# Four of five tiles' attention moved into the expert stage of a two-layer trunk step

## The chip, the cores and the metric

One core of one Trainium2 chip runs the whole program. The metric is device time in microseconds (us); the kernel before took 4471.31 us, the median of three runs (4464.34 to 4503.39). The core's engines are TensorE (PE in the profile, PEld its weight loads), VectorE (DVE), ScalarE (ACT), GpSimd (POOL) and SyncE (SP); every engine runs its own list of instructions in order, and semaphores tie the lists together.

## What is computed

Two layers over 640 tokens of 1024 values: 512 latent tokens and 128 prompt tokens, each group with its own modulation vectors. Cut to what matters (`l` is the layer; `m` comes from a conditioning vector through `ada_w`):

```python
shift1, scale1, gate1, shift2, scale2, gate2 = split(silu(cvec) @ ada_w[l] + ada_b[l])
h = rms_norm(x, norm1_g[l]) * (1 + scale1) + shift1
gla_in, conv_in, aq, ak, av = split(h @ w_in[l])
o_gla = two_way_gated_linear_attention(gla_in)        # columns 0:256 of the mix
u = silu(group_layer_norm(dwconv(conv_in)))           # columns 256:512
q, k = rope(rms_norm(aq)), rope(rms_norm(ak))         # 8 heads of 64, 2 key heads
o_att = softmax(q @ [cached_k, k].T / 8) @ [cached_v, v]   # columns 512:1024
x = x + gate1 * (concat(o_gla, u, o_att) @ w_out[l])
h2 = rms_norm(x, norm2_g[l]) * (1 + scale2) + shift2
# experts: for each token and each of 8 heads
qry = h2 @ wq                                         # 128 values a head
s1, s2 = qry[:64] @ keys1.T, qry[64:] @ keys2.T       # 128 scores each
idx, sc = the 16 best of 16 x 16 sums of the 16 best of s1 and of s2
w = softmax(sc) * gelu(h2 @ peer_u[idx].T)            # 16 gathered rows of 1024
x = x + gate2 * sum(w * peer_v[idx])                  # 16 gathered rows of 1024
```

Latent tokens see 640 keys (128 cached ones and their own 512), prompt tokens their own 128.

## The kernel before, in words

The tokens are five tiles of 128 (`NT`): tiles 0 to 3 latent, tile 4 prompt. `x` stays on the chip (`X`), and nearly everything else lies in one large array, the arena (`A`), whose regions are used again from stage to stage. Each engine's program is written out by hand, in blocks for SP, POOL, PE, ACT and DVE, and each has one function per stage, called for layer 0 and then layer 1: `project`, `attention`, `gla`, `out_project`, `peer` (the expert stage). At three points of a layer all engines but SP meet at a barrier (`phase_end`); one stands between `attention` and `gla`.

*Attention* is a loop of 40 steps, one for each tile and head (`STEPS`). In a round PE makes the scores of step i (`scores`), transposes the probabilities of step i-2 (`transposes`, 128 columns at a time), and multiplies them with the values of step i-3 (`values`); DVE takes the maximum (L1334), ACT the exponential with the bias of that maximum and the sum (L1046), and DVE and ACT in turns copy the transposed probabilities (L1343, L1054). After each tile the sum's reciprocal is applied and the result transposed into `MIX`. In fixed rounds of the same loop DVE and ACT prepare the decays of the gated linear attention: four of them, each with four parts on DVE (`decay`: L1362, the scan L1365, L1368 and L1370 or L1373, and L1377 or L1379), exponentials on ACT, and three products (`decayed`: L1385, L1387, L1389), by the tables `DECAY_AT`, `EXP_AT`, `PRODUCT_AT`. In layer 0 every third round from round 2 also computes a chunk of 256 modulation columns from `ada_w` (`mod_chunk`, 64 matmul instructions with `cond_silu` in the trace), seven of them here; SP loads their slabs in two buffers and stores the rows to DRAM. `keep_busy` is a set of matmuls on constants whose result nobody reads.

*out_project* multiplies the mix with `w_out` in two halves of 512 rows per tile (`mix(t, half)`, eight matmuls of 512 columns each), DVE applies the gate and adds into `X`, and the first tile is normed for the experts (`normed`, `tile_transposes`), with the first queries (`query`, eight matmuls of 128 columns) and key scores (`key_scores`) in between.

*peer* takes 40 heads (8 of each tile). POOL issues gathers (indirect DMAs of 128 rows of 4 KB) in turns, row k of U for head g+1 (L536) and row k of V for head g (L544), into two rings of `RING` = 8 slots. DVE takes a dot product of every U row with the tile's normed values (L1506); ACT makes 64x64 diagonals of the weights (L1219), and PE multiplies two V rows at a time with them (eight matmuls of the program, 16 instructions in the trace, 64x512) and sums into PSUM over a whole tile. The list for head g also holds, on PE, the query and the key scores of head g+3; on DVE, behind dot 7, the whole choice of the rows of head g+2 (`route`, L1451 to L1496); on ACT the exponentials for the gate. At a tile's end ACT copies the sum out of PSUM (L1227 and L1229), with PE adding the two halves of the lanes in between, and the next tile's 48 matmul instructions of transposes and queries follow. POOL waits for a slot by `u_free` and `v_free`.

The listing below holds the functions that the change touches, and what calls them.

## Time and profile before

| what | before |
|---|---|
| runs | 4464.34, 4471.31, 4503.39 us, median 4471.31 |
| span of the profiled execution | 4460.4 us (10.9 under the median) |
| busy over the span | PE 66%, DVE 62%, POOL 61%, ACT 22% |
| attention, layer 0 (first maximum to the barrier) | 264.4 to 411.8 |
| attention, layer 1 | 2472.0 to 2599.0 |
| gla, layers 0 and 1 | to 493.4 and to 2675.9 |
| out_project, to the first gather | to 582.5 and to 2764.6 |
| expert stage | to about 2259 and to about 4441 |
| rate of transfers in the expert stage | 403 to 409 GB/s in nearly all fortieths of the span |

The profile shows one execution. Its windows view gives for a stretch the busy time of PE, PEld, DVE, ACT and POOL with the number of instructions, the granted clock of TensorE as a share of full speed, the busy share of the DMA engines, and GB/s. The timeline lists instructions one after the other (equal ones that follow each other are one row, with x and their number): start, duration, engine, line, what is written and read, shapes, and in brackets how long the engine was idle before and what released it. A matmul of the program on f32 data is two instructions in the trace.

### The profile page before, as it was taken

The page shows a single profiled execution, that of the slowest core. Times are in us where ns is not written, and L with a number is a line of the kernel's source. Part 1 is how long each engine was busy: PE and PEld are TensorE (multiplying, and loading weights), DVE is VectorE, ACT ScalarE, POOL GpSimd, SP SyncE. Part 2 cuts the span into 40 slices and gives each one's busy share as a digit, 9 for nine tenths or more (in the row PEclk, how much of TensorE's full clock was granted, in tenths as well). Part 3 has the DMA queues.
Part 4 walks back from the last instruction along what each step waited for, and adds up shares of the span by engine and source line. Part 5 has one row for each costly group of instructions (what it writes and reads, how often), then busy time and mean ns, then how long its engine had stood idle before and what let it go on. Part 6 is the DMA issues. An engine that isn't in the chain of part 4 may idle for free.

```text
span 4460.4 us, 50088 instructions
## 1 busy us (share of the span) xinstructions
PE 2962.0 (66%) x17386; PEld 1272.4 (29%) x17386; DVE 2771.3 (62%) x6333; ACT 968.2 (22%) x2391; POOL 2706.9 (61%) x2762
## 2 busy tenths in 40 slices
PE   7999845656566656665579987466655656665665
PEld 4567521211221211221135663112212212222211
DVE  2526376677677677667526454776776776776673
ACT  2133112122122122222121431121221222222221
POOL 3800047777777777777739001677777777777775
PEclk9998878787877887788789978778788777878778
DMA  6642269999999999999941113999999999999998
GB/s 219 197 134 70 86 256 409 409 409 407 404 408 404 406 404 406 405 406 405 403 139 39 39 31 113 374 409 409 404 408 408 403 406 405 401 408 406 406 403 345
DMA packets 471181, 1450.20 MB, mean 325 GB/s; under 512 B 54165, under 2 KB 131345, under 8 KB 470801
## 3 DMA queue, kind: packets, MB, share of 16 engines
q0 software_dynamic: 368640, 1342.34, 76.0%
q1 hardware_dynamic: 102290, 104.66, 7.3%
q8 instruction: 140, 2.29, 0.2%
q14 instruction: 111, 0.91, 0.1%
HBM read 1443.62 MB, written 3.21 MB: 324 GB/s over the span
## 4 chain that ended last, share of the span: by engine, by line
PE 24%; DMA 22%; DVE 18%; issue 17%; POOL 15%; DVEq 1%; ACT 1%; SPq 1%; POOLq 0%; ACTq 0%
PE ps L561 23%; DMA arena<-in_peer_u,expert_rows 12%; DMA arena<-in_peer_v,expert_rows 10%; DVE arena L1506 8%; POOL arena L536 8%; POOL arena L544 8%; DVE arena L1454 1%; DVE top_indices L1453 1%; DVE arena L1485 1%; DVE arena L1488 1%; DVE chosen_pair L1490 1%; DVE top_values L1456 1%; DVE best_positions L1453 0%; DMA arena<-in_ada_w 0%; DVE top_indices L1458 0%
## 5 line engine op out<-in xcount | busy, mean ns | idle before, releaser
L561 PE MATMUL ps<-arena 64*64 64x512 f32 (+5 forms) x14768 | 2730.3, 679 | 1407.3 <-issue 1170.4
L1506 DVE CUSTOM_DVE_ANT_0 arena<-arena,ps 128x1024 f32<-128x1024 f32 x1280 | 1526.4, 1218 | 890.9 <-DMA arena<-in_peer_u,expert_rows 888.7
L561 PEld LDWEIGHTS ps<-arena 64*64 64x64 f32 (+2 forms) x14768 | 1117.3, 177 | 3005.8 <-issue 2893.7
L536 POOL DMA_INDIRECT arena<-in_peer_u,expert_rows x1280 | 1222.1, 955 | 682.8 <-issue 322.9
L544 POOL DMA_INDIRECT arena<-in_peer_v,expert_rows x1280 | 1211.3, 946 | 412.2 <-issue 353.3
L1219 ACT ACTIVATE arena<-constants,expert_weight 128x64 f32<-128x64 f32 x1280 | 380.3, 339 | 1383.6 <-PE ps L561 1359.9
L522 POOL MEMSET arena<- 128x4224 f32 x2 | 7.2, 3618 | 346.1 <-ACTq L257 346.1
L1334 DVE TENSOR_REDUCE score_max<-ps 128x1 f32<-128x640 f32 (+1 forms) x80 | 57.3, 716 | 205.3 <-PE ps L561 205.0
L515 POOL TENSOR_SCALAR arena<-arena,vec_columns 128x512 f32<-128x512 f32 x120 | 153.4, 1289 | 10.2 <-issue 10.2
L1146 ACT ACTIVATE arena<-ps 128x256 f32<-128x256 f32 x80 | 30.7, 384 | 478.7 <-PE ps L561 465.2
L1159 ACT ACTIVATE expert_gelu<-expert_act 128x16 f32<-128x16 f32 x80 | 17.3, 216 | 445.1 <-DVE expert_act L1506 445.1
L1506 DVE DVE_READ_ACCUMULATOR2_ANT expert_act<- 128x1 f32 x1280 | 104.9, 82 | 0.0
L518 POOL TENSOR_TENSOR arena<-arena 128x640 f32<-128x640 f32 x60 | 97.5, 1626 | 8.8 <-issue 0.2
L1154 ACT ACT_TABLE_LOAD x78 | 100.1, 1283 | 1.4
L1159 ACT ACT_TABLE_LOAD x76 | 97.5, 1283 | 1.3
L525 POOL MEMSET arena<- 128x2048 f32 x2 | 3.6, 1806 | 148.9 <-DVEq L257 148.9
L561 PE MATMUL ps<-arena,constants 1*2 1x128 f32 (+3 forms) x404 | 76.9, 417 | 13.4 <-ACT arena L1227 11.6
L1306 DVE SCALAR_TENSOR_TENSOR arena<-arena,vec_columns 128x512 f32<-128x512 f32 x120 | 82.3, 760 | 0.1
L1524 DVE TENSOR_TENSOR arena<-ps,arena 128x1024 f32<-128x1024 f32 x10 | 12.2, 1225 | 111.8 <-PE ps L561 111.8
L1046 ACT ACTIVATE arena<-ps,score_neg_max 128x640 f32<-128x640 f32 (+1 forms) x80 | 56.7, 709 | 108.3 <-DVE score_neg_max L1335 105.1
L1139 ACT ACTIVATE arena<-ps 128x128 f32<-128x128 f32 x80 | 22.1, 277 | 255.3 <-PE ps L561 245.3
L1028 ACT ACTIVATE arena<-ps 128x640 f32<-128x640 f32 (+1 forms) x32 | 22.5, 703 | 210.7 <-PE ps L561 210.7
(165 smaller groups left out, 1832.3 us busy)
## 6 DMA issues: line engine op xcount, KB each, us to landing
arena<-in_ada_w SPq DMA_DIRECT2D x40, 1024.0 KB
arena<-in_peer_u,expert_rows POOLq DMA_INDIRECT x1280, 10.6
arena<-in_peer_v,expert_rows POOLq DMA_INDIRECT x1280
arena<-in_w_in SPq DMA_DIRECT2D x32, 512.0 KB, 4.0
arena<-in_ada_w SPq DMA_DIRECT2D x4, 2048.0 KB, 18.5
arena<-in_w_out SPq DMA_DIRECT2D x4, 2048.0 KB, 8.3
arena<-in_peer_wq SPq DMA_DIRECT2D x2, 4096.0 KB, 18.4
peer_modulation<-modulation_rows SPq DMA_DIRECT2D x4, 1536.0 KB, 11.3
```

The costliest lines, as they stand in the source:

```text
L515: pool.tensor_scalar(CV[:, 0, o:o + n], src, w, None, ALU.mult)
L518: pool.tensor_tensor(CX[:, 0, :], CX[:, 0, :], CV[:, 0, :], ALU.add)
L536: pool.indirect_dma_start(UR[:, k % RING, :], None, u_rows, bass.IndirectOffsetOnAxis(ap=rows[:, g % LIVE, k:k + 1], axis=0))\
L544: pool.indirect_dma_start(VR[:, k % RING, :], None, v_rows, bass.IndirectOffsetOnAxis(ap=rows[:, g % LIVE, k:k + 1], axis=0))\
L561: return pe.matmul(out, lhsT, rhs, start=start, stop=stop)
L1046: act.activation(PR[:, i % 2, 0:nk], pair(i % 2)[:, 0:nk], ACT.Exp, bias=nmax[:, i % 4:i % 4 + 1], scale=0.125, accum_out=psum_p[:, t % 2, ...
L1154: act.activation(gexp[:, g % LIVE, :], centred[:, :], ACT.Exp, accum_out=gsum[:, g % LIVE:g % LIVE + 1]).then_inc(S["exp_done"], 1)
L1159: act.activation(gelu_h[:, :], act_h[:, :], ACT.Gelu).then_inc(S["gelu_done"], 1)
L1219: act.activation(DG[:, k % DIAGS, :], eye2, ACT.Copy, scale=w_h[:, k:k + 1])\
L1306: st.do(stt(dst, src, w, dst, ALU.mult, ALU.add))
L1334: st.link(dve.reduce_max(smax[:, i % 4:i % 4 + 1], pair(i % 2)[:, 0:keys_of(t)[1]], AX.X))
L1506: dve.tensor_tensor_reduce(out=UR[:, k % RING, :], in0=UR[:, k % RING, :], in1=pair(1), scale=1.0, scalar=0.0, op0=ALU.mult, op1=ALU.add, ...
```

## The change

Attention in its own stage is cut to tile 0 and six heads of tile 1 (`STEPS`, 14 steps; the loop keeps 42 rounds, so that the tables and the seven chunks keep their places). The other 34 steps (`LSTEPS`) run in the expert stage, one in each of its first 34 heads. There PE makes the scores ahead of the pair of V rows 6 (`late_scores`), DVE takes the maximum ahead of dot 8 of its next head, ACT the exponential at row 10, DVE makes a diagonal of the reciprocal sum ahead of dot 11 (`late_share`), PE turns and scales the probabilities with that diagonal ahead of row 12 (`late_turn`, in place of a transpose), ACT copies them at 14, and PE multiplies with the values at the start of the next head (`late_values`). The second half of the mix of tile t+1 is done in heads 2 and 3 of tile t (`late_mix`, `late_residual`), with squares and root after it.

What these steps read has to live through the expert stage: queries, keys, values, and one half of `w_out`. So the rings of gathered rows have 6 slots, the normed tile has one buffer and no longer two, and the modulation rows are held for one group of tokens at a time: the prompt's come in the course of the expert stage (SP's `peer`), its first gate for out_project into `GATEP`. The routing on DVE is cut into four parts that stand between dots. The `keep_busy` in round 11 goes, and one of six matmuls at the end of attention comes.

```diff
 WRING = 3
-RING = 8
...
+        AQ = at3(33536, 4, NTOK)
+        KTD = at3(36096, 2, 768)
...
+        MIXA = A[:, 32512:33536].rearrange("p (s j n) -> p s j n", s=2, j=4)
...
+        GATEP = at(0, D)
...
+        VR = at3(6144, RING, D)
...
+        H2 = at(26624, D)
...
+        LATE = PSF[:, 3456:4096]
...
-        STEPS = [(t, h) for t in range(NT) for h in range(8)]
+        AHEAD = 6
+        STEPS = [(0, h) for h in range(8)] + [(1, h) for h in range(AHEAD)]
         NS = len(STEPS)
...
+        ROUNDS = 42
+        LSTEPS = [(1 + (AHEAD + g) // 8, (AHEAD + g) % 8) for g in range(8 * (NT - 1) - AHEAD)]
+        NL = len(LSTEPS)
...
+                load_rows(l, 1, GATEP.unsqueeze(1), 2, 1, "gatep_in")
...
+                sp.wait_ge(S["bx_done"], 2 * (NT - 1) * l + 6)
+                load_rows(l, 1, GATE1.unsqueeze(1), 2, 1, "gatep_in")
+                sp.wait_ge(S["h2_copied"], NT * l + NT - 1)
+                sp.wait_ge(S["h2t_ps"], 2 * (NT * l + NT - 1))
+                load_rows(l, 1, MOD2[:, 0:2, :], 3, 2, "modp_in")
+                sp.dma_start(H2, norm2_g[l:l + 1, :].to_broadcast([P, D])).then_inc(S["gain2_in"], 16)
+                sp.wait_ge(S["y_ready"], NT * l + NT - 1)
+                load_rows(l, 1, MOD2[:, 2:3, :], 5, 1, "gate2p_in")
...
+                    m = n * TOPK + k
+                    if m >= RING:
+                        pool.wait_ge(S["u_free"], m + 1 - RING)
...
-                for i in range(NS + 4):
-                    if i == 11:
-                        if l == 0:
-                            pe.wait_ge(S["m_row_done"], WIDE + IN_PROJECT + 3)
-                        keep_busy(7, 4)
+                for i in range(ROUNDS):
                     if i < NS:
                         scores(i)
...
+                    if ended(i, 4) is not None:
+                        out_transposes(ended(i, 4), i)
+                pe.wait_ge(S["ex_done"], 4 * l + 3)
+                keep_busy(6, 6)
...
+                    last = half == 1 or t > 0
                     for k in range(4):
...
-                for t in (0, 1):
-                    mix(t, 0)
-                    mix(t, 1)
+                mix(0, 0)
+                mix(0, 1)
+                mix(1, 0)
...
+                def late_turn(g):
+                    t, h = LSTEPS[g]
+                    pe.wait_ge(S["bp_ready"], NL * l + g + 1)
+                    pe.wait_ge(S["bd_ready"], NL * l + g + 1)
+                    of = LATE if t < NT_S else PS[:, 7, 0:P]
+                    for s in range(keys_of(t)[1] // P):
+                        m = mm(of[:, P * s:P * s + P], LPR[:, P * s:P * s + P], LDG)
+                    m.then_inc(S["bt_ps"], 1)
...
+                        if k == 0:
+                            if 0 < g <= NL:
+                                late_values(g - 1)
+                            if g + 3 < T:
                                 query(l, g + 3)
-                            if k == 6:
+                        if k == 2:
+                            if late_half(g):
+                                late_mix(g)
+                            if g + 3 < T:
                                 key_scores(l, g + 3)
-                        pe.wait_ge(v_in[k % RING], n * 32 + 16 * (k // RING + 1))
-                        pe.wait_ge(v_in[k % RING + 1], n * 32 + 16 * (k // RING + 1))
-                        pe.wait_ge(S["diag_ready"], n * TOPK + k + 2)
+                        if k == 4 and h == HEADS - 4 and t + 1 < NT:
+                            pe.wait_ge(S["bo_out"], NL * l + min(g, NL))
+                            pe.wait_ge(S["bm_read"], 2 * (NT - 1) * l + late_halves(g))
+                            tile_transposes(l, t + 1)
+                        if k == 6 and g < NL:
+                            late_scores(g)
+                        if k == 12 and g < NL:
+                            late_turn(g)
...
+                        if k == 2 and 0 < g <= NL:
+                            late_out(g - 1)
+                        if k == 2 and g + 3 < T:
+                            query_out(l, g + 3)
+                        if k == 4:
+                            if g + 3 < T:
                                 scores_out(l, g + 3)
-                            if k == 13:
-                                gate_exp(l, g + 3)
+                            if h == HEADS - 4 and t + 1 < NT:
+                                tile_out(l, t + 1)
+                        if k == 5 and g + 2 < T:
+                            gate_exp(l, g + 2)
+                        if k == 8 and late_half(g) and h == 3:
+                            act.wait_ge(S["bx_done"], 2 * (NT - 1) * l + 2 * (t + 1))
+                            square(l, t + 1, TMP)
+                        if k == 10 and g < NL:
+                            late_exp(g)
+                        if k == 12 and late_half(g) and h == 3:
+                            deviation(l, t + 1)
+                        if k == 14 and g < NL:
+                            late_evacuate(g)
                         if n * TOPK + k >= DIAGS:
                             act.wait_ge(S["v_free"], n * TOPK + k + 1 - DIAGS)
...
+            def route_first(l, g):
+                dve.wait_ge(S["sc_now"], T * l + g + 1)
+                top16(top_v[:, 0, :], top_i[:, 0, :], SCC[:, 0, :], SC2[:, 0, :])
+            def route_second(l, g):
+                top16(top_v[:, 1, :], top_i[:, 1, :], SCC[:, 1, :], SC2[:, 1, :])
                 dve.drain().then_inc(S["sc_taken"], 1)
...
+            def late_max(l, g):
+                nk = keys_of(LSTEPS[g][0])[1]
+                of = LATE if nk == NTOK else PS[:, 7, 0:P]
+                dve.wait_ge(S["bs_ps"], NL * l + g + 1)
+                st.link(dve.reduce_max(bmax[:, 0:1], of, AX.X))
+                ts(bnmax[:, 0:1], bmax[:, 0:1], -0.125, None, ALU.mult).then_inc(S["bn_ready"], 1)
+            def late_share(l, g):
+                dve.wait_ge(S["bp_ready"], NL * l + g + 1)
+                st.link(dve.reciprocal(brec[:, 0:1], bsum[:, 0:1]))
+                ts(LDG, ident, brec[:, 0:1], None, ALU.mult).then_inc(S["bd_ready"], 1)
+            def late_residual(l, g):
+                t, hf = late_half(g)
+                c = slice(512 * hf, 512 * hf + 512)
+                dve.wait_ge(S["bm_ps"], 2 * (NT - 1) * l + late_halves(g))
+                if t == NT_S:
+                    dve.wait_ge(S["gatep_in"], 32 * (l + 1))
+                tt(TMP[:, c], PS[:, 7, :], GATE1[:, c], ALU.mult).then_inc(S["bm_read"], 1)
+                dve.wait_ge(S["bm_read"], 2 * (NT - 1) * l + late_halves(g))
+                tt(X[:, t, c], X[:, t, c], TMP[:, c], ALU.add).then_inc(S["bx_done"], 1)
             def head_dots(l, g):
                 n = T * l + g
...
-                    if k == 8 and g + 2 < T:
-                        route(l, g + 2)
-                    dve.wait_ge(u_in[k % RING], n * 32 + 16 * (k // RING + 1))
-                    dve.tensor_tensor_reduce(out=UR[:, k % RING, :], in0=UR[:, k % RING, :], in1=pair(1),
+                    if k == 1 and 2 <= g + 1 < T:
+                        route_rows(l, g + 1)
+                    if k == 4 and late_half(g - 1):
+                        late_residual(l, g - 1)
+                    if k == 8 and 0 <= g - 1 < NL:
+                        late_max(l, g - 1)
+                    if k == 9 and late_half(g - 1) and (g - 1) % HEADS == 3:
+                        mean_square(l, g // HEADS + 1)
+                    if k == 10 and g + 2 < T:
+                        route_first(l, g + 2)
+                    if k == 11 and 0 <= g - 1 < NL:
+                        late_share(l, g - 1)
+                    if k == 12 and g + 2 < T:
+                        route_second(l, g + 2)
+                    if k == 14 and g + 2 < T:
+                        route_pairs(l, g + 2)
...
-                    if h == 1 and t + 1 < NT:
-                        normed(l, t + 1)
                     if h == 2 and t:
                         residual(l, t - 1)
+                    if h == 4 and t + 1 < NT:
+                        if t + 1 == NT_S:
+                            dve.wait_ge(S["modp_in"], 16 * (l + 1))
+                            dve.wait_ge(S["gain2_in"], 16 * (2 * l + 2))
+                            scale_gain(H2)
+                        inverse_root(l, t + 1)
+                        normed(l, t + 1)
```

Three places of the lists. First PE in out_project, layer 0: `L561` (before) and `L614` (after) are the line of the matmul helper, 128x512 rows belong to the mix, 128x128 to queries, 128x256 to key scores. Before:

```order
L561 MATMUL ps<-arena 128x512 [waits res_read]
L561 MATMUL ps<-arena 128x512 x7
L561 MATMUL ps<-arena 128x256 [waits q_ready]
L561 MATMUL ps<-arena 128x512 x8
L561 MATMUL ps<-arena 128x512 [waits res_read]
L561 MATMUL ps<-arena 128x512 x7
L561 MATMUL ps<-arena 128x128 [waits sc_now,q_ready]
L561 MATMUL ps<-arena 128x128 x7
L561 MATMUL ps<-arena 128x512 x8
```

and of the change:

```order
L614 MATMUL ps<-arena 128x512 [waits res_read]
L614 MATMUL ps<-arena 128x512 x7
L614 MATMUL ps<-arena 128x256 [waits q_ready]
L614 MATMUL ps<-arena 128x512 [waits res_read]
L614 MATMUL ps<-arena 128x512 x7
L614 MATMUL ps<-arena 128x128 [waits sc_now,q_ready]
L614 MATMUL ps<-arena 128x128 x7
```

Between two rows that wait for `res_read` there stand eight matmuls of the mix and no longer sixteen.

Second, PE in the expert stage from one head to the next (64x512 rows are pairs of V rows, with the waits for their two slots). Before:

```order
L561 MATMUL ps<-arena 64x512 [waits diag_ready,v_in5,v_in4]
L561 MATMUL ps<-arena 64x512 x7
L561 MATMUL ps<-arena 64x512 [waits diag_ready,v_in7,v_in6]
L561 MATMUL ps<-arena 64x512 x7
L561 MATMUL ps<-arena 128x128 [waits sc_now,q_ready]
L561 MATMUL ps<-arena 128x128 x7
L561 MATMUL ps<-arena 64x512 [waits diag_ready,v_in1,v_in0]
L561 MATMUL ps<-arena 64x512 x7
```

and of the change:

```order
L614 MATMUL ps<-arena 128x128 [waits bd_ready,bp_ready]
L614 MATMUL ps<-arena 128x128 x4
L614 MATMUL ps<-arena 64x512 [waits diag_ready,v_in1,v_in0]
L614 MATMUL ps<-arena 64x512 x7
L614 MATMUL ps<-arena 64x512 [waits diag_ready,v_in3,v_in2]
L614 MATMUL ps<-arena 64x512 x7
L614 MATMUL ps<-arena 64x128 [waits bt_out]
L614 MATMUL ps<-arena 64x128 x4
L614 MATMUL ps<-arena 128x128 [waits sc_now,q_ready]
L614 MATMUL ps<-arena 128x128 x7
L614 MATMUL ps<-arena 64x512 [waits diag_ready,v_in5,v_in4]
L614 MATMUL ps<-arena 64x512 x7
```

The turning, with its waits for ACT (`bp_ready`) and DVE (`bd_ready`), stands two pairs ahead of a head's end, and the values, with their wait for ACT's copy (`bt_out`), ahead of the next head's query.

Third, DVE's dots in the expert stage (`L1506` before, `L1684` after). Before, 26 rows of routing stood between the dots of slots 7 and 0; these are the first and the last of them:

```order
L1506 ISA arena,expert_act<-arena,ps 128x1024 [waits u_in7]
L1506 ISA expert_act 128x1
L1451 MAX top_values<-arena 128x8 [waits sc_now]
L1453 MAX_INDEX top_indices<-top_values,arena 128x8
...
L1492 SCALAR_TENSOR_TENSOR chosen_expert<-chosen_pair 128x16
L1496 TENSOR_SCALAR expert_rows<-chosen_expert 128x16
L1506 ISA arena,expert_act<-arena,ps 128x1024 [waits u_in0]
```

and of the change, from dot 7 to dot 10:

```order
L1642 TENSOR_REDUCE late_score_max<-ps 128x1 [waits bs_ps]
L1643 TENSOR_SCALAR late_score_neg_max<-late_score_max 128x1 [waits dve_step]
L1684 ISA arena,expert_act<-arena,ps 128x1024 [waits u_in0]
L1684 ISA expert_act 128x1
L1684 ISA arena,expert_act<-arena,ps 128x1024 [waits u_in1]
L1684 ISA expert_act 128x1
L1578 MAX top_values<-arena 128x8 [waits sc_now]
L1580 MAX_INDEX top_indices<-top_values,arena 128x8
L1581 MATCH_REPLACE arena<-top_values,arena 128x128
L1583 MAX top_values<-arena 128x8
L1585 MAX_INDEX top_indices<-top_values,arena 128x8
L1684 ISA arena,expert_act<-arena,ps 128x1024 [waits u_in2]
```

A part of the routing is five rows here, and the maximum of a step of attention, with its wait for PE (`bs_ps`), stands among the dots.

## Rows read from the trace of the kernel before

**Rows 1.** The page's first line.

```profile
span 4460.4 us, 50088 instructions
```

**Rows 2.** Windows view: stretch, length, then PE, PEld, DVE, ACT, POOL, clock, DMA, GB/s.

```profile
264.00:412.00 148.00, 140.33 (x1212) 104.82 (x1211) 74.67 (x142) 66.73 (x139) 0.20 (x1) 0.97 0.35 115
...
583.00:2259.00 1676.00, 978.05 (x5804) 324.64 (x5804) 1145.28 (x2747) 333.20 (x923) 1214.78 (x1280) 0.79 1.01 401
...
2472.00:2599.00 127.00, 122.76 (x706) 91.44 (x705) 74.65 (x142) 64.86 (x132) 0.04 (x1) 0.96 0.10 34
```

**Rows 3.** Timeline of PE, attention of layer 0.

```profile
278.21 1.96 PE L561 MATMUL ps<-arena,cond_silu 128*32 128x128 f32 x64
...
289.82 1.96 PE L561 MATMUL ps<-arena,cond_silu 128*32 128x128 f32 x64 [1.30 <-DMA arena<-in_ada_b]
...
310.76 3.65 PE L561 MATMUL ps<-constants 128*128 128x512 f32 x8
```

**Rows 4.** Timeline, attention of layer 1: DVE at step 14, POOL at the barrier.

```profile
2522.36 0.82 DVE L1334 TENSOR_REDUCE score_max<-ps 128x1 f32<-128x640 f32 x1 [1.29 <-PE ps L561]
...
2598.96 3.62 POOL L522 MEMSET arena<- 128x4224 f32 x1 [146.78 <-ACTq L257]
```

**Rows 5.** Lines view of DVE, 2472 to 2599: busy us, mean ns, idle before.

```profile
L1365 DVE TENSOR_TENSOR_SCAN arena<-constants,arena 128x640 f32<-128x640 f32 x4 | 5.9, 1481 | 0.0
...
L1385 DVE SCALAR_TENSOR_TENSOR arena<-arena 128x640 f32<-128x640 f32 x4 | 3.3, 816 | 0.0
...
L1370 DVE TENSOR_TENSOR arena<-arena 128x640 f32<-128x640 f32 x2 | 1.6, 818 | 0.0
...
L1377 DVE COPY arena<-arena 128x640 f32<-128x640 f32 x2 | 1.0, 482 | 0.0
```

**Rows 6.** Timeline of PE, out_project and start of the experts, layer 1.

```profile
2712.27 47.54 PE L561 MATMUL ps<-arena 128*128 128x128 f32 x132 [0.69 <-ACT arena L1164]
2761.20 2.05 PE L561 MATMUL ps<-arena 128*128 128x128 f32 x16 [1.39 <-DVE arena L1524]
2765.47 0.70 PE L561 MATMUL ps<-arena 128*128 128x256 f32 x2 [2.21 <-ACT arena L1139]
```

**Rows 7.** Timeline of POOL, start of the expert stage, layer 1.

```profile
2798.44 0.94 POOL L536 DMA_INDIRECT arena<-in_peer_u,expert_rows  x1 [10.04 <-DVE expert_act L1506]
```

**Rows 8.** Gathers: POOL's waits, the instruction and its landing, 1000 to 2100; then 620 to 640.

```profile
POOL arena L536 <- DVE expert_act L1506: 55.5, 74, 2.4
...
L536 POOL DMA_INDIRECT arena<-in_peer_u,expert_rows x425: 935/941/1737, 1000.9 to 2098.7; - x142
...
DMA to landing us min/median/max: 9.4/10.6/11.5
...
GB/s 352 352 344 360 393 262 311 320 295 344 320 369 361 352 410 426 385 401 369 393 426 410 418 418 410 426 410 426 418 410 426 401 418 426 410 393 410 418 426 401
DMA packets 2119, 7.71 MB, mean 385 GB/s; under 512 B 237, under 2 KB 237, under 8 KB 2119
...
DMA to landing us min/median/max: 6.4/6.4/6.4
```

**Rows 9.** Timelines, expert stage of layer 0: PE's pairs, and a tile's turn.

```profile
921.82 3.69 PE L561 MATMUL ps<-arena 64*64 64x512 f32 x16 [3.88 <-issue]
...
1025.08 1.95 PE L561 MATMUL ps<-arena 64*64 64x512 f32 x16 [1.71 <-issue]
...
954.57 1.02 ACT L1227 ACTIVATE arena<-ps 128x1024 f32<-128x1024 f32 x1 [1.90 <-PE ps L561]
...
958.71 6.01 PE L561 MATMUL ps<-arena 128*128 128x128 f32 x48 [1.12 <-ACT arena L1229]
```

**Rows 10.** Timeline of DVE, first and last instruction of one routing.

```profile
848.46 0.30 DVE L1451 MAX8 top_values<-arena 128x8 f32<-128x128 f32 x1 [0.30 <-ACT arena L1146]
...
858.82 0.17 DVE L1496 TENSOR_SCALAR expert_rows<-chosen_expert 128x16 uint32<-128x16 f32 x1
```

**Rows 11.** Timeline of PE, scores of one step in attention of layer 1.

```profile
2542.66 1.34 PE L561 MATMUL ps<-arena 64*128 64x512 f32 x4
```

More of the change, by code:

```diff
@@ L30 @@
 WRING = 3
-RING = 8
+RING = 6
 DIAGS = 4
@@ new lines, in build @@
+        w_v = at3(7168, KT, 384)
+        LA = at3(10240, 4, NTOK)
+        win = [at3(12800 + 1024 * i, KT, P) for i in range(WRING)]
+        vec_rows = A[0:R_END, 15872:16000]
+        CK = at(16000, P)
+        SQ = at(16128, NTOK)
+        SD = at(16768, NTOK)
+        RT = at(17408, N_SAMPLE)
+        KC = at(17920, P)
+        KOUT = at(18048, P)
+        GA = A[0:32, 18176:18816]
+        UPW = N_SAMPLE + N_PROMPT + 4 * PAD
+        UP = at3(18816, 2, UPW)
+        CG = at3(20480, 2, NTOK)
@@ new lines, in build @@
+        CV = at3(21760, 2, NTOK)
+        AK = at(23040, NTOK)
+        GK = at3(23680, 2, NTOK)
+        GQ = at3(24960, 2, NTOK)
+        GG = at3(26240, 2, NTOK)
+        CX = at3(27520, 2, NTOK)
+        PRT = at3(5120, 2, NTOK)
+        OTOK = at(6400, 512)
+        PR = at3(31104, 2, NTOK)
+        LZ = at3(12928, 4, NTOK)
+        KK = LZ
+        KD = [at(15488 + NTOK * i, NTOK) for i in range(4)]
+        QD = at3(20480, 4, NTOK)
+        KKT = A[:, 0:2560].rearrange("p (i t f) -> p i t f", i=4, t=NT)
@@ L303, in build, with ended, late_vals, late_half @@
         NU = len(UNITS)
-        STEPS = [(t, h) for t in range(NT) for h in range(8)]
+        AHEAD = 6
+        STEPS = [(0, h) for h in range(8)] + [(1, h) for h in range(AHEAD)]
         NS = len(STEPS)
+        LAST_OF = {0: 7, 1: NS - 1}
+        HEADS_OF = {0: 8, 1: AHEAD}
+        ROUNDS = 42
+        LSTEPS = [(1 + (AHEAD + g) // 8, (AHEAD + g) % 8) for g in range(8 * (NT - 1) - AHEAD)]
+        NL = len(LSTEPS)
+        def ended(i, lag):
+            for t, last in LAST_OF.items():
+                if i == last + lag:
+                    return t
+            return None
+        def late_vals(t):
+            return [CVAL] + [VT[:, s, 256:384] for s in range(NT_S)] if t < NT_S else [VT[:, NT_S, 256:384]]
+        def late_half(g):
+            t, h = g // HEADS, g % HEADS
+            return (t + 1, h - 2) if 0 <= g < T and h in (2, 3) and t + 1 < NT else None
+        def late_halves(g):
+            return len([x for x in range(g + 1) if late_half(x)])
         def keys_of(t):
@@ L868, in mix @@
                 def mix(t, half):
-                    if t >= 2 and half == 0:
+                    if t >= 2:
                         pe.wait_ge(S["res_read"], NT * l + t - 1)
@@ L1071, in attention @@
                 act.wait_ge(S["z_ready"], 4 * (l + 1))
-                for i in range(NS + 5):
+                for i in range(ROUNDS):
                     if i == 2:
@@ L1249, in start, with scale_gain @@
                 dve.memset(eps_c[:, :], EPS)
-            def scale_gain(mod, gain):
-                for g in GROUPS:
-                    st.do(stt(mod[:, 1, g, :], mod[:, 1, g, :], 1.0, gain, ALU.add, ALU.mult))
-                st.after(st.n)
+            def scale_gain(gain):
+                st.link(stt(MOD2[:, 1, :], MOD2[:, 1, :], 1.0, gain, ALU.add, ALU.mult))
             def project(l):
@@ L1389, in decayed @@
                         st.do(tt(KK[:, i, :], GK[:, hp, :], KK[:, i, :], ALU.mult))
-                for i in range(NS + 3):
+                for i in range(ROUNDS):
                     if i < NS:
@@ L1399, in attention @@
                         decayed(*part_at(i, PRODUCT_AT, 3))
-                    if i >= 10 and i % 8 == 2:
-                        normalise((i - 10) // 8)
+                    if ended(i, 3) is not None:
+                        normalise(ended(i, 3))
             def gla(l):
```

340 lines of the change are left out of this document (178 added, 162 removed).

## The prediction

> **What bounds the kernel now.** I read the page first, for the span [rows 1], then the busy time by stretches [rows 2], then a timeline of each stretch that the change touches. In [rows 2] the reader is to compare two kinds of stretch. In the expert stretch (583 to 2259) the DMA share stands at 1.01 and 401 GB/s, while PE is busy for 978 us of 1676, DVE for 1145 and POOL for 1215: the transfers set the end. In the attention stretch (2472 to 2599) the DMA share is 0.10 and PE is busy 122.76 of 127: TensorE sets the end, and the transfers lie idle. So the same PE work costs its full time in the one and nothing in the other, as long as it fits into what is idle there.
>
> **The change, part by part.** The sums stand against the profiled execution's span of 4460.4 us [rows 1]; the median of the three runs, 4471.3, lies 10.9 above it, which I add at the end.
>
> *Attention, layer 0: -47 (-40 to -52).* Left are 14 of 40 steps, seven modulation chunks, and the decays on DVE and ACT. The chunks now set the pace: two of them start 11.61 us apart, and the second waited for its slab [rows 3]. The seventh starts at 278.21 + 6 x 11.61 = 347.9 and ends 2.3 later; ACT takes its rows (to about 352) before it goes on with the exponentials of decay 1. Behind these come, at the durations of [rows 5], the three products of decay 1 (3 x 0.82 = 2.5), the four parts of decay 3 (4.0), two more groups of products (5.0) and a us of passing: 364.5, against 411.80 where the stretch ends [rows 2]. If the chunks come a us later each it is -40; if their slabs come earlier, -52.
>
> *Attention, layer 1: -53 (-45 to -58).* No chunks here. The fourteenth step's maximum stood at 2522.36 [rows 4]; the eight constant matmuls that go were 3.65 us on PE [rows 3], so 2518.7, and after its copy 2520.4. Then DVE has the scan and the rest of the decays: 3.3 x 4 + 5.9 + 1.6 x 3 + 1.0 = 24.9 in all ([rows 5], whose four rows stand for nine groups), less 0.8 done before; it ends at 2544.5, and with the last exponential at 2546, against 2598.96, where POOL passes the barrier [rows 4]. The constant matmuls that are new at the stage's end lie beside that exponential.
>
> *out_project: -28 per layer, -56.* 132 instructions, two for each of the program's 66 matmuls, took 47.54 us [rows 6]; less two queries (2.05) and two key scores (0.70), 42.0 for 48 matmuls of 512 columns, 0.876 each. Of the 32 that go, 24 stand in this row and 8 just before it. PE runs without a pause here, so all of it is on the path. The gatherings also waited for the squares of tiles 1 to 4, and now for tile 0's alone: 1.5 each for one such ACT pass (1.02, the pass over 1024 columns in [rows 9], and half a us to pass it on), -3.
>
> *Expert start-up: -10 (0 to -20).* POOL stood still for 10.04 us before a gather early in the stage [rows 7], as long as a whole routing on DVE, which took 10.4 us in one piece [rows 10]. Cut in four, with dots between, half of that goes: -5 per layer. The rings of 6 fill sooner, so I don't take all of it.
>
> *More bytes: +13 (0 to +13).* Five rows of 0.52 MB per layer (gate, two of modulation, a gain, the second gate) move into the expert stage: 2.6 MB at 405 GB/s, 6.5 us per layer, where the DMA is full. SP's queue issues them between waits and holds nothing else there that anyone waits for.
>
> *Work moved into the expert stage: 0 for DVE and ACT, +10 (0 to +80) for PE.* 34 heads of 40 now hold a step of attention. DVE has 1676 - 1145 = 531 us free [rows 2]; a maximum of at most 0.82 and a scaling (under 0.48, the smaller copy in [rows 5]) with two small ones are 1.6 x 34 = 54. A head takes 41.4 us: 424 pairs of gathers from 1000.9 to 2098.7, 2.589 each [rows 8], by 16. PE's work in it at the full clock: eight pairs of V rows (1.95 [rows 9]), a query 2.05 and key scores 0.70 [rows 6], late scores 1.34 [rows 11], turning and values 1.3 each (five matmuls, 5/8 of a query), and 0.7 of mixing (32 x 0.876 over 40 heads): 23. At the lower clock (3.69 a pair [rows 9], so 1.89 times as long): 43.4. Before, it was 34.7 there. But PE is not held at the lower clock: the granted clock is 0.79 over the stretch and 0.96 in the attention stretch, where PE was busy throughout [rows 2].
>
> *The rings.* Six slots of V rows last 6 x 2.59 = 15.5 us. A row lands 10.6 us after its issue where the queue is full, and 6.4 where it was short [rows 8]; it waits for its partner (2.6) and is used in 2 to 3.7. At 6.4 that makes 11 to 12.7, at 10.6 all of the 15.5; so rows will be under way for less long than now, and PE may be 3 to 4.5 us late before POOL waits for it. A head's change costs PE 1.3 + 2.05 before its first pair, twice that at the lower clock; a half of the mixing 3.5 (4 x 0.876); a tile's turn 4.1 with its ACT pass (954.57 to 958.71), and 6 of transposes which now come later in the head [rows 9]. So the slack is used up once or twice a tile, a us or so each: +10 over both layers. A U row is held for its landing and a dot only, and DVE's longest piece falls from 10.4 to about 4: ten us of slack and more. POOL waited for DVE 74 times, 55.5 us, in 1100 us [rows 8], and the DMA share stayed full.
>
> Every gather's own row says one thing more: 935, 941 and 1737 ns at least, median and most [rows 8], over 425 that ran beside each kind of DVE instruction. The Trainium skill (SBUF — State Buffer, section "SBUF: two separate sides") states that a DVE instruction in a two-port mode, or with two SBUF inputs against a GpSimd instruction that reads SBUF, has a shared port pair for its whole length, and that GpSimd then cannot write the descriptors of the DMAs it issues. By it the 34 scalings and 8 additions into X would hold POOL up for at most 23 us a layer (an estimate from the rows of 0.48 and 0.82), +46 in all, 4371. The median stands 6 ns above the least, so the sum goes by that row, with 0.
>
> **Sum.** -47 - 53 - 56 - 3 - 10 + 13 + 10 = -146: span 4314, and with the 10.9 a median of **4325**.
>
> **Rivals.**
> - *The ring of 6 is too short wherever heads change* (0.20). For it: 3 to 4.5 us of slack against 3.4 to 6 of lag, in each head and not twice a tile. Against: PE catches up within the head. One us lost in each of 80 heads, in place of the allowance's 10: 4395.
> - *Slower: twelve rows can't keep the DMA engines full* (0.07), all through the expert stage. Where landing took 6.4 us, five gathers were under way (two issued every 2.59), and the rate was 385 GB/s; at 10.6, eight, it was 405. If rows that are landed and not yet used leave fewer than five, the rate falls below that. It costs more than the change saves from 156 / 80, some 2 us a head: 43.4 us, 386 GB/s. At 369 GB/s, as several fortieths of the window with the short queue show [rows 8], a head takes 45.5: 4315 + 328 = 4643. Against it: twelve slots hold eight under way and four landed, and U rows are held for little more than a dot.
> - *PE is the bound at the lower clock* (0.09): 43.4 us a head, 2.0 more in 68 heads, +136 in place of the 10: 4451. Against it: the clock rises where PE does more.
> - *The attention stage keeps its length* (0.04): the loop still has 42 rounds; if DVE's and ACT's decays set their pace, the other terms are left: 4471 - 46 = 4425. Against it: DVE is busy 74.65 of 127 [rows 2].
>
> **How the numbers follow.** The forecast has 0.60; its own range, with the ends that can fall together, is 4285 to 4350. With the first rival it is 0.80, so the range goes on to 4395 and a margin: **4285 to 4405**. A measurement of this kernel tells about 1% (45 us) from no change. Faster: the forecast, the first rival and the last, which lies at that edge, 0.84; within 1%: PE at the lower clock, 0.09; slower: 0.07.
>
> **What would show it.** Right: attention stretches of about 100 and 75 us; PE's row in out_project near 26 (24 matmuls fewer); in the expert stretch 405 GB/s and 41.4 us a head, POOL's waits for PE rare and under 4 us. Wrong: POOL waiting for PE in every head (first rival); the steady rate under 390 GB/s with landings under 6 us (second); PE busy 0.95 of the stretch at a granted clock near 0.5 (third); DVE without idle time in the attention stretch at its old length (fourth).

## The result, and the profile after

The changed kernel takes **4265.4 us** (median of four runs, 4260.06 to 4268.16); its time is 0.9539 of the kernel before, 95% interval 0.9502 to 0.9577. The forecast was 4325, with 4285 to 4405 as its range: the direction was right, but the forecast lacked more than a quarter of the gain, and the time lies outside the range. Some executions of the kernel before, and of those built on it, take 40 to 45 us longer in attention and gla of layer 0, and the ratios count them, so a ratio can be off by up to 0.7% and small differences are read from the expert stages' own times.

The page of the changed kernel's profile: span, busy time, and GB/s in 40 slices of the span.

```profile
span 4262.7 us, 50565 instructions
...
PE 2935.2 (69%) x17564; PEld 1294.4 (30%) x17564; DVE 2786.3 (65%) x6443; ACT 999.3 (23%) x2477; POOL 2695.7 (63%) x2762
...
GB/s 217 210 124 79 144 408 413 419 401 418 419 408 419 417 406 419 419 410 419 414 128 42 21 96 229 419 417 405 418 417 409 418 417 409 415 418 418 393 419 340
```

The span is 197.7 us shorter than that of [rows 1]. The surprise stands in the last line: the expert stage now moves up to 419 GB/s in a slice, where no slice of the kernel before had more than 409. The windows view of the changed kernel (columns as in [rows 2]) has the two expert stages and attention of layer 1:

```profile
512.00:2159.00 1647.00, 1061.86 (x6352) 391.02 (x6356) 1183.97 (x2870) 381.93 (x1044) 1210.20 (x1279) 0.81 1.01 410
...
2365.00:2440.00 75.00, 69.30 (x317) 51.15 (x315) 27.45 (x49) 32.29 (x55) 0.00 (x0) 0.81 0.08 29
...
2595.00:4245.00 1650.00, 1051.69 (x6356) 393.63 (x6360) 1185.65 (x2870) 382.02 (x1044) 1211.04 (x1280) 0.83 1.01 410
```

The expert stretch holds more work on PE and DVE than [rows 2] had and is shorter, at the same DMA share of 1.01. Attention has a granted clock of 0.81 in the stretch shown, where it was 0.96.

By stages, each from its first event to the next stage's (first maximum, barrier, first and last gather):

| stage | before | after | difference | forecast |
|---|---|---|---|---|
| attention, layer 0 | 147.4 | 104.8 | -42.7 | -47 |
| attention, layer 1 | 126.9 | 87.5 | -39.4 | -53 |
| gla, both layers | 158.5 | 162.1 | +3.6 | 0 |
| out_project, both layers | 177.8 | 118.5 | -59.3 | -59 |
| expert stage, layer 0 | 1676.2 | 1647.4 | -28.9 | +6.5 |
| expert stage, layer 1 | 1676.2 | 1650.0 | -26.2 | +6.5 |
| the rest | | | -4.8 | 0 |

A row of PE's timeline in out_project of layer 1 answers to [rows 6]: 84 instructions (two for each matmul) where there were 132, 26.93 us where there were 47.54.

```profile
2564.71 26.93 PE L614 MATMUL ps<-arena 128*128 128x128 f32 x84 [0.69 <-ACT arena L1268]
```

So out_project did what was forecast, attention gave less, and the two expert stages, which I had expected to grow by 13 us, shrank by 55.

### The profile page after: what moved, and what is told of

Read it like the earlier page. It is cut to its first block, busy times and chain, and to the rows that moved or that the text cites. A ratio compares the mean times of both kernels' runs of the same rounds, so it can differ in the third digit from the quotient of the medians.

```text
span 4262.7 us, 50565 instructions
## 1 busy us (share of the span) xinstructions
PE 2935.2 (69%) x17564; PEld 1294.4 (30%) x17564; DVE 2786.3 (65%) x6443; ACT 999.3 (23%) x2477; POOL 2695.7 (63%) x2762
## 4 chain that ended last, share of the span: by engine, by line
PE 29%; DMA 22%; POOL 21%; issue 18%; DVE 7%; ACT 2%; SPq 1%; POOLq 0%; DVEq 0%; ACTq 0%
PE ps L614 29%; DMA arena<-in_peer_v,expert_rows 11%; POOL arena L588 10%; POOL arena L597 10%; DMA arena<-in_peer_u,expert_rows 10%; DVE arena L1684 3%; DMA arena<-in_ada_b 1%; DMA arena<-in_ada_w 0%; ACT L1258 0%; DVE arena L1538 0%; ACT arena L1355 0%; ACT arena L1357 0%; PE ps L898 0%; SPq L489 0%; DVE arena L1581 0%
## 5 line engine op out<-in xcount | busy, mean ns | idle before, releaser
L614 PE MATMUL ps<-arena 64*64 64x512 f32 (+6 forms) x15160 | 2716.0, 645 | 1210.8 <-issue 985.7
L1684 DVE CUSTOM_DVE_ANT_0 arena<-arena,ps 128x1024 f32<-128x1024 f32 x1280 | 1543.3, 1217 | 719.6 <-DMA arena<-in_peer_u,expert_rows 705.1
L614 PEld LDWEIGHTS ps<-arena 64*64 64x64 f32 (+3 forms) x15160 | 1155.5, 173 | 2763.2 <-issue 2664.9
L1460 DVE TENSOR_REDUCE score_max<-ps 128x1 f32<-128x640 f32 x28 | 23.1, 825 | 164.2 <-PE ps L614 164.2
L1684 DVE DVE_READ_ACCUMULATOR2_ANT expert_act<- 128x1 f32 x1280 | 105.4, 82 | 0.0
L1309 ACT ACTIVATE arena<-ps 128x640 f32<-128x640 f32 (+1 forms) x52 | 29.8, 573 | 306.4 <-PE ps L614 306.4
L614 PE MATMUL ps<-arena,constants 1*2 1x128 f32 (+3 forms) x404 | 78.2, 428 | 13.4 <-ACT arena L1355 11.6
L1133 ACT ACTIVATE arena<-ps 128x640 f32<-128x640 f32 (+1 forms) x32 | 22.5, 703 | 209.1 <-PE ps L614 209.1
L614 PE MATMUL ps<-arena,cond_silu 128*32 128x128 f32 x1536 | 53.4, 296 | 21.9 <-issue 14.1
```

The costliest lines, as they stand in the source:

```text
L614: return pe.matmul(out, lhsT, rhs, start=start, stop=stop)
L1309: act.activation(LPRT[:, 0:nk], of, ACT.Copy).then_inc(S["bt_out"], 1)
L1684: dve.tensor_tensor_reduce(out=UR[:, m % RING, :], in0=UR[:, m % RING, :], in1=pair(1), scale=1.0, scalar=0.0, op0=ALU.mult, op1=ALU.add, ...
```

## The experiments

**First question: who made the expert stage faster?** Two theories stood at first: A, POOL's issuing sets the pace, and the routing in one piece had held it up (the 55.5 us of [rows 8]); B, the shorter rings let the transfers go faster. Two parts of the change, the cut routing and the shorter rings, were put on the kernel before, each by itself, and the routing was put back into one piece in the changed kernel.

*Routing in four parts, on the kernel before:*

```diff
-                    if k == 8 and g + 2 < T:
-                        route(l, g + 2)
+                    if k == 1 and 2 <= g + 1 < T:
+                        route_rows(l, g + 1)
+                    if k == 10 and g + 2 < T:
+                        route_first(l, g + 2)
...
```

> The kernel before (rings of 8, all attention in its own stage) with the routing cut into the change's four parts, at the change's places between the dots, and the gate's exponential where the change has it; nothing else. Theory A (POOL's issuing sets the pace of the expert stage: 32 gathers of 1.245 us are 39.8 us a head, and the whole routing on DVE made POOL wait 2.1 us a head for slots of U): POOL's waits for DVE over 0.3 us go, a head takes 39.9 to 40.6 us in place of 41.4, the rate rises from 405 to 415 GB/s or more, 4360 to 4415 us. Theory B (the shorter ring does it: with fewer rows under way the DMA engines serve them faster): rings of 8, so landings stay near 10.6 us, a head near 41.4 us, 4460 to 4475 us.

Measured: ratio 0.994 (0.9894 to 0.9985); expert stages of 1667.2 and 1668.7 us. POOL's waits in 1000 to 2100 of this kernel (line, what it waited for, us in total, times, longest), and the landing of its gathers:

```profile
POOL arena L544 <- PE ps L561: 56.8, 79, 2.1
POOL arena L536 <- DVE expert_act L1522: 31.7, 104, 0.3
...
DMA to landing us min/median/max: 11.8/14.1/15.5
```

The long waits for DVE are gone, as A said, and nothing came of it but 8 us a stage at the start: rows now take 14.1 us to land in place of 10.6, PE gets its V rows late, and POOL waits for PE. The transfers were the bound, at 406 GB/s. A falls as the cause; B's landings near 10.6 us were not met either, but its 41.4 us a head were.

*Rings of 6, on the kernel before:*

```diff
-RING = 8
+RING = 6
...
```

> The kernel before with rings of 6 in place of 8 and nothing else; the routing stays in one piece. Theory A: the two slots that go take 2 x 2.6 = 5.2 us of cover from the routing's 10.4 us, so POOL waits 5 to 7 us a head for DVE in place of 2.1: 44 to 46.5 us a head, 4680 to 4870 us. Theory B: fewer rows under way, landing near 8 us, 418 GB/s, 40.3 to 40.6 us a head: 4390 to 4415 us.

Measured: ratio 1.0238 (1.017 to 1.0307), 1733.5 and 1731.5 us a stage. POOL's waits of this kernel, 1000 to 2100:

```profile
POOL arena L536 <- DVE expert_act L1508: 82.8, 57, 4.5
POOL arena L544 <- PE ps L561: 19.4, 38, 3.3
```

B's gain is not there; the waits behind the routing grow from 2.4 us at most to 4.5, though not as far as A had it (42.8 us a head, not 44 to 46.5).

*The routing in one piece again, in the changed kernel:*

```diff
-                    if k == 1 and 2 <= g + 1 < T:
-                        route_rows(l, g + 1)
+                    if k == 8 and g + 2 < T:
+                        route(l, g + 2)
...
```

> The changed kernel with the routing in one piece again, ahead of dot 8, and nothing else undone (one drain of DVE stands where the routing's own had stood). Theory A: with rings of 6 POOL waits 5 to 7 us a head for DVE: 44 to 46.5 us a head, 4540 to 4740 us. Theory B: the ring is still short, so a head stays at 40.3 to 40.6 us: 4255 to 4280 us.

Measured: 4432.69 us, ratio to the kernel before 0.9869 (0.9814 to 0.9924), stages of 1731.8 and 1738.4, which lies between the two theories and fits neither. So in the changed kernel the parts are worth 86 us a stage. On the kernel before they are worth 8 with rings of 8, and 57 with rings of 6, as the next run shows beside the last one.

*Parts and rings of 6 together, on the kernel before* (both edits above), in case each needs the other:

> The kernel before with the routing in four parts and rings of 6: two parts of the change together, without any late attention. Theory F (both are needed: fewer rows under way let the DMA engines go faster than 405 GB/s, and the parts keep POOL from waiting for DVE with so short a ring): landing 6 to 9 us, 40.2 to 40.7 us a head, 413 GB/s or more, 4375 to 4405 us. Rival D (something else of the change, its layout or the work in the heads, raised the rate): 41.4 us a head or more, 4440 to 4470 us.

Measured: ratio 1.0009 (0.9961 to 1.0057), 1676.7 and 1674.6 us a stage, and this landing:

```profile
DMA to landing us min/median/max: 6.6/9.0/10.5
```

Rows land sooner, since fewer are under way, and the rate stays at 404 GB/s. Against the parts alone the shorter ring costs 8 us a stage. Two more runs, both with the four parts: 8 slots of which POOL uses 6 at a time (its edit follows), and rings of 7:

```diff
+UNDERWAY = 6
-                    if n * TOPK + k >= RING:
-                        pool.wait_ge(S["u_free"], n * TOPK + k + 1 - RING)
+                    if n * TOPK + k >= UNDERWAY:
+                        pool.wait_ge(S["u_free"], n * TOPK + k + 1 - UNDERWAY)
...
```

> The kernel before with the routing in four parts and its 8 slots, at their old addresses, but POOL issues a gather only when all but five of that ring's earlier rows are used, so that at most six are under way or held, as with rings of 6. Theory F: as with rings of 6, 40.2 to 40.7 us a head, 4375 to 4405 us. Rival E (it is the fewer addresses written, not the fewer rows under way): 41.4 us a head, 4440 to 4470 us. Rival D: the same as E.

> The kernel before with the routing in four parts and rings of 7. Theory F: between the two, landing 9 to 12 us, 40.4 to 41.3 us a head, 4390 to 4440 us; if the rate depends on rows under way it falls smoothly from 6 to 8. Rival D: 41.4 us, 4440 to 4460 us.

Measured: 0.9955 (0.9912 to 0.9997) with 8 slots and 6 in use, 0.9946 (0.9901 to 0.9992) with rings of 7; no stage under 1671 us, so neither gains anything on the parts alone (1667.2 and 1668.7). Theory F falls too: the number of rows under way did not set the rate anywhere between six and eight. What was left were things that the change moves without naming them. One is where a ring slot starts. The arena comes after all other tensors, and one of those (24,576 bytes of each partition) has gone and four small ones have come; in the compiled programs the arena starts at byte 78208 of a partition before and at 53760 after. The first is 128 bytes past a multiple of 256, and so is each slot of 4096 bytes. By these two numbers the four small tensors take 128 bytes, and it is they that changed the start, since 24,576 is itself a multiple of 256.

*128 unused bytes ahead of the arena*, in the kernel with the four parts (to a multiple of 256), in the changed kernel (away from it), in the kernel before; and 256 in the changed kernel:

```diff
+        sb("pad", [P, 32])
         A = sb("arena", [P, 37680])
```

> The kernel before with the routing in four parts (rings of 8), and a tensor of 32 numbers (128 bytes) that nobody uses ahead of the arena, so that every ring slot starts at a multiple of 256 bytes; before, all slots start 128 bytes past one, and in the changed kernel, where other tensors ahead of the arena have gone, at a multiple. Theory J (the start of the row in SBUF sets the rate: 405 GB/s against 418): 40.1 to 40.6 us a head, 413 GB/s or more, 4350 to 4385 us. Rival K (something else of the changed kernel raised the rate): 41.4 us a head, as without the shift, 4440 to 4455 us.

> The changed kernel with the same unused 128 bytes ahead of the arena, which put its ring slots 128 bytes past a multiple of 256; nothing else. Theory J: 41.3 to 41.6 us a head, 405 GB/s, 4315 to 4340 us. Rival K: no change, 4258 to 4272 us.

> The kernel before with the 128 bytes and nothing else; the routing in one piece, rings of 8. Theory J: rows land sooner, so the slots cover most of the routing's 10.4 us; 40.2 to 40.9 us a head, 4375 to 4420 us. If POOL's waits for DVE stay as they are and only now cost time: 41 to 41.5 us a head, 4430 to 4460 us. Rival K: 4455 to 4470 us.

> The changed kernel with 256 unused bytes ahead of the arena: its slots start at a multiple of 256 that is no multiple of 512. Theory J with 256 bytes as the step: no change, 4258 to 4272 us. Theory J with 512 as the step: as with 128 bytes, 4315 to 4340 us.

| kernel | slots start at a multiple of 256 | ratio (95%) | expert stages, us |
|---|---|---|---|
| before | no | 1 | 1676.2, 1676.2 |
| before, shifted | yes | 0.9801 (0.9732 to 0.9870) | 1638.0, 1636.3 |
| four parts | no | 0.9940 (0.9894 to 0.9985) | 1667.2, 1668.7 |
| four parts, shifted | yes | 0.9814 (0.9735 to 0.9893) | 1626.8, 1626.3 |
| changed | yes | 0.9539 (0.9502 to 0.9577) | 1647.4, 1650.0 |
| changed, shifted by 128 | no | 0.9715 (0.9646 to 0.9784) | 1690.9, 1687.0 |
| changed, shifted by 256 | yes | 0.9532 (0.9465 to 0.9600) | 1646.4, 1652.8 |

The windows view, 1000 to 2100, of the kernel before with the shift, then of the changed kernel with the shift by 128 (POOL's number in brackets counts gathers):

```profile
1000.00:2100.00 1100.00, 672.85 (x4004) 225.21 (x4004) 781.86 (x1888) 231.83 (x637) 824.30 (x870) 0.80 1.02 415
```

```profile
1000.00:2100.00 1100.00, 705.94 (x4128) 256.96 (x4128) 777.36 (x1895) 251.38 (x687) 793.25 (x837) 0.80 1.02 403
```

Theory J is shown in both directions: 128 bytes that nobody uses make the kernel before 75 us faster and the changed one 83 us slower (4348.27 against 4265.4, 8 more than the theory's expectation), and 256 bytes do nothing. The DMA share is 1.02 in both windows; it cannot tell 403 GB/s from 415.

The packets, one of 4096 bytes for each row, show where the time goes. The gathers' DMA queue in the same window (packets, MB, and the time its packets took as a share of 16 engines' span), first of the kernel before, then of the same with the shift:

```profile
q0 software_dynamic: 122286, 445.29, 102.0%
```

```profile
q0 software_dynamic: 124952, 454.99, 101.9%
```

At the same share more packets pass: one takes 143.5 ns on the mean and not 146.8, with the small ones counted. By the trace's records of the 4096-byte packets alone, 99% take 159 ns or less after the shift; before it 44% do, and nearly all of the others take 160 to 172. All kernels of this record with slots off a multiple of 256 look like the unshifted one (39 to 56% at 159 ns or less), all with slots at one like the shifted one (97% and more). The engines that read the slots are not what changed: a dot of DVE takes 1.22 us at either start.

The Trainium skill (DMA: Bandwidth & Descriptors, section "How a descriptor splits into AXI transactions") states that a transaction of up to 256 bytes has to start at a multiple of 256, and that a descriptor that starts elsewhere also fetches bytes that it does not use and spends beats on them. For a row of 4096 bytes that starts 128 past, an estimate from this rule is 132 beats for 128, 3.1% more. Here it is the start of the bytes written that moved, so the runs do not show this rule to be the reason. They agree with it in the step (256, and not 512; 128 past is the only other start that was tried) and nearly in the mean: the stages with four parts differ by 2.5%. Packet by packet they do not agree: 44% pay nothing and others up to 8%. At the new start the transfers are still the bound: 4096 packets of 159 ns on 16 engines make some 40.7 us a head (an estimate from these records, which overlap a little, as a share of 1.02 says), the four parts run at 40.5, and POOL's own 32 x 1.245 = 39.8 lies just below.

**Second question: why did attention of layer 1 give 39 us and not 53?** PE's timeline of the changed kernel, round 11 of the loop:

```profile
2407.75 2.50 PE L614 MATMUL ps<-arena 128*128 128x64 f32 x14
2412.79 1.30 PE L754 MATMUL ps<-constants,arena 128*128 128x128 f32 x5 [2.54 <-ACT arena L1157]
```

and the windows ahead of that and behind it:

```profile
2370.00:2408.00 38.00, 37.21 (x190) 25.68 (x191) 13.56 (x25) 20.26 (x37) 0.00 (x0) 1.00 0.16 58
2408.00:2438.00 30.00, 26.59 (x112) 22.71 (x112) 11.92 (x22) 11.05 (x17) 0.00 (x0) 0.56 0.00 1
```

PE waits 2.54 us for ACT, and for the rest of the stage the granted clock is near its lower level; five transposes take 1.30 us that took 0.77. In the kernel before the eight constant matmul instructions stood at just this place (3.65 us, in layer 0 those of [rows 3]). Put back:

```diff
                 for i in range(ROUNDS):
+                    if i == 11:
+                        if l == 0:
+                            pe.wait_ge(S["m_row_done"], WIDE + IN_PROJECT + 3)
+                        keep_busy(7, 4)
```

> The changed kernel with the eight constant matmul instructions put back into round 11 of the attention loop, where TensorE waits for ScalarE's long logarithm; the ones at the stage's end stay too. Theory C (without them TensorE idles 2.5 us there, and the granted clock goes to its lower level for the rest of the stage, which is why attention in layer 1 took 87.5 us and not 75): the clock of the stretch stays near 1.00, layer 1's attention takes 73 to 80 us, layer 0's 98 to 104, 4245 to 4258 us. Rival (the clock there costs nothing, since DVE and ACT set the end): 3.65 us a layer are added, 4268 to 4275 us.

Measured: 4256.83 us, ratio to the kernel before 0.9466 (0.9418 to 0.9513). The same place in this kernel, PE's timeline and the window behind it:

```profile
2400.71 3.65 PE L614 MATMUL ps<-constants 128*128 128x512 f32 x8
...
2405.56 0.77 PE L754 MATMUL ps<-constants,arena 128*128 128x128 f32 x5
```

```profile
2400.00:2424.00 24.00, 19.05 (x120) 14.33 (x119) 15.65 (x27) 13.02 (x21) 0.00 (x0) 0.92 0.00 1
```

Attention of layer 1 takes 77.6 us, 10 less, near the forecast 75. It is 77.6 in both profiles that have the constants, and 86.9 to 87.5 in the four of the changed kernel and its variants without them. The clock behind the constants is 0.92, not quite the expected 1.00. Layer 0's stays at 104.6, just over the expected 98 to 104, although the clock of its last 28 us rose from 0.58 to 0.73; TensorE does not set the end there, which fits the forecast's chunks and decays. The rival, that 3.65 us are only added, falls.

**Third question: what is left above POOL's own pace?** POOL's waits in the changed kernel, 1000 to 2100:

```profile
POOL arena L597 <- PE ps L614: 42.7, 62, 4.3
POOL arena L588 <- DVE expert_act L1684: 27.2, 89, 0.3
```

V slots are short, U slots are not. The same twelve slots, 5 for U and 7 for V, with the constants of the last experiment kept:

```diff
-RING = 6
+URING, VRING = 5, 7
...
```

> The changed kernel with the constant matmuls put back in round 11 and the same twelve slots split 5 for U and 7 for V. Theory G (what is left above POOL's own 39.8 us a head are POOL's waits for V slots, 43.7 us in 1100, mostly where tiles change): they fall under 20 us in 1100, 39.9 to 40.3 us a head on the mean, 4215 to 4245 us. Rival H (a U ring of 5 is too short: a row takes 8 us to land, 1.2 to be used, and DVE's pieces between dots take up to 4, against 5 x 2.5 = 12.5): POOL waits for DVE as it now waits for PE, 4256 to 4300 us.

Measured: **4237.53 us**, ratio to the kernel before 0.944 (0.9367 to 0.9512), faster than both kernels, and 19 us under the one with the constants alone. Its waits:

```profile
POOL arena L588 <- DVE expert_act L1688: 36.1, 61, 2.5
POOL arena L597 <- PE ps L614: 14.7, 40, 2.6
```

The waits for PE fall to a third, as theory G said, and some move to DVE, as H said. But the pace that G drew from this is missed: a head takes 40.8 us, not 39.9 to 40.3, so that the time lies in G's range is in part luck. The transfers run at 415 GB/s with the engines full, near the 40.7 us estimated above, so by that estimate this bound, and not POOL's waits, is most of what is left. The stages' gain is small (1644.3 and 1645.3 us, against 1646.7 and 1652.6 with the constants alone), so half of the 19 us lies elsewhere: 4 of them in layer 1's gla (82.3 and 78.0 us), which the split doesn't touch. What of the 19 is the split's own stays open.

## Why the prediction was wrong, point by point

- **The step that failed is the pace of the expert stage.** I took 41.4 us a head as given ("the transfers set the end", at 405 GB/s) and let only waits and bytes change it. That the transfers set it was right, as the four parts by themselves showed. That their rate would stay was not: the change moves the arena, and at the rows' new start a head takes 40.9 us at 415 GB/s, with all the added work in it; the start alone gives 83 us. Nothing in the prediction looked at where a row starts. At the old starts the changed kernel takes 4348, 23 above the forecast and inside its range.
- *Attention, layer 0*, -47: -42.7, and inside its own bounds. *Layer 1*, -53: -39.4, under them. The 3.65 us that I subtracted for the constant matmuls were bought: without them PE idles and goes on at the lower clock. With them the stage came to -49.3, inside its bounds.
- *out_project*, -59 with the squares: -59.3. The price of a matmul (0.876; by the row of the changed kernel, less the same queries and key scores, 0.89) and the path were right.
- *Expert start-up*, -5 a layer: the four parts gave -9.0 and -7.5 a stage on the kernel before. POOL's 10.04 us of [rows 7] went whole there, not by half.
- *Bytes +13, PE's lag +10*, in all +23: at the old starts, the changed kernel's stages are 23.7 and 18.3 us longer than those with the parts alone, +42. Of this the rings of 6 are 15 (9.5 and 5.9, by the run of parts and rings together); for late work and bytes 27 are left, and I can't part these two. All in all the stage would have come to +25.5 where I summed +13.
- *DVE's and GpSimd's shared port.* The changed kernel's gathers, 1000 to 2100:

```profile
L588 POOL DMA_INDIRECT arena<-in_peer_u,expert_rows x430: 933/937/1592, 1001.5 to 2098.1; - x144
```

  With the added DVE work they last no longer than the 935, 941 and 1737 of [rows 8]; no row shows POOL held up by it, and 0 stands as the term. The lock that the Trainium skill (SBUF — State Buffer, section "SBUF: two separate sides") describes is not seen in this kernel's gathers.
- *The 10.9 us between span and median.* The changed kernel's profiled execution took 1.8 us more than its span. The 10.9 were mostly the spread of three runs, not time around the span, and put some 9 us too much into the forecast.
- *Rivals.* The short ring costs little more than the allowance of 10, not a us a head (rings of 6 with the parts: 15 us, 0.2 a head). The sign that was named for that rival did show, though: POOL waited for PE 62 times in some 27 heads, up to 4.3 us, where I had called such waits rare and under 4. With the transfers as the bound, that cost little: the split into 5 and 7, which took two thirds of these waits away, shortened the stages by 2 and 7 us. Fewer rows under way do not starve the DMA engines (404 GB/s with landings of 9.0). PE did not stay at the lower clock in the expert stage (0.81 and 0.83). Attention did not keep its length.

## What to carry to other kernels

When a change adds or drops tensors, look at where the targets of the busiest transfers then start, and price that before anything else moves: here 128 bytes were worth 83 us, beside 110 for all the rest of the change. A DMA share of 1 suggests that transfers are the bound, but it does not prove it, and it says nothing of how many bytes a busy engine moves: it was 1.02 at 403 and at 415 GB/s, and 1.00 at 395 with the whole routing in the changed kernel, where POOL waited for DVE up to 4.6 us at a time. Compare GB/s and the time of a packet with what the same chip does elsewhere. And work that looks idle, like matmuls on constants, is only free to remove once the clock of the rows behind it has been asked for.

## What the runs showed of the hardware

Gathered rows of 4096 bytes went to SBUF at 402 to 406 GB/s where they started 128 bytes past a multiple of 256 (six kernels, 1000 to 2100 us), and at 414 to 415 where they started at one (six kernels); the two with a whole routing and rings of 6 stood at 392 (128 past) and 395 (at one). A 4096-byte packet took 159 ns at a multiple of 256, and 128 past it 159 to 172, in nearly all cases (160.4 and 164.0 on the mean in the kernel before, with and without the shift). With the transfers as the bound, landing times from 9.0 to 14.1 us went with the same 404 to 406 GB/s: they showed how many rows were queued, not how fast they moved. With PE's wait of 2.54 us the granted clock went from 1.00 to 0.50 (1.2 of 2.4 GHz), and it stayed there until the constant matmuls at the stage's end; with eight constant matmul instructions in that place the five transposes behind took 0.77 us, as at 1.00, and not 1.30.
